# Value products of block-causal attention as pairs of 64 key rows into two banks, with a new table of places

### What does this kernel compute?

```
z = rms(x) @ w_in                      # q, k, v, gate of two groups of 4 heads
o_g = rms(gated linear attention) * silu(r)
s1 = q1 @ k1.T / 8 ; s2 = q2 @ k2.T / 8         # halves of 64
mask = (k_pos // 64) <= (q_pos // 64) ; bias = -slope * |q_pos - k_pos|
p = softmax(s1 + bias) - lam * softmax(s2 + bias)
o_d = rms(p @ v) * (1 - lam_init)               # v: 4 heads x 128
x = x + rms([o_g, o_d] @ w_out)
x = x + rms(relu(rms(x) @ w_up)**2 @ w_down)    # 1024 -> 4096 -> 1024
```

### What does the change do?

The value products of a step with 0 < m < g (neither the first nor the last block of a head's row of blocks) are cut into matmuls of 64 key rows. Rows 0 to 63 go to one bank while rows 64 to 127 go to the other; a second round swaps the banks. The first round stands where the value products stood, the second behind the scores of the next step, with a wait on the new semaphore `pva`. From step to step the order of the two rounds' banks alternates. First and last blocks keep the 128-row matmuls. There are four buffers of exponentials for three. All entries of PLAN are new; of the table the last three kinds are shown. The scratch output of the squares of the first MLP rows goes to other buffers, with waits for them.

```diff
 VW = 130
-NPT = 3
+NPT = 4
...
+def row_steps(steps):
+
+    n_all = len(steps)
+    return [0 < m < g and n + 3 < n_all for n, (gi, h, m, g) in enumerate(steps)]
+
+
+def row_maps(rows):
+
+    out = []
+    for n, r in enumerate(rows):
+        out.append(1 - out[n - 1] if n and rows[n - 1] else 0)
+    return out
...
 PLAN = {
...
-    "FX": [493.3, 508.2, 537.6, 544.6],
-    "FN": [497.7, 528.2, 542.1, 545.1],
-    "FT": [516.6, 529.1, 542.3, 545.1],
...
+    "FX": [494.3, 506.1, 517.7, 529.6],
+    "FN": [495.6, 506.3, 518.1, 530.7],
+    "FT": [496.1, 512.7, 527.7, 541.3],
 }
...
-    PT = [at("PT%d" % i, [128, 2, 512]) for i in range(NPT)]
+    PT = [at("PT%d" % i, [128, 2, 512]) for i in range(3)]
...
+    PT.append(at("PT3", [128, 2, 512], where=cur[0] - 2048))
...
+    in_rows = row_steps(steps)
+    row_map = row_maps(in_rows)
...
                 if n + 2 < NP_:
                     pe.wait_ge(S["exp"], n + 1)
                     scores(pe, n + 2)
+                if n >= 1 and in_rows[n - 1]:
+                    pe.wait_ge(S["pva"], sum(in_rows[:n]))
+                    half_values(pe, n - 1, 1 - row_map[n - 1]).then_inc(S["pv"], 1)
+            elif kind == "PV" and in_rows[o]:
+                pe.wait_ge(S["exp"], o + 1)
+                half_values(pe, o, row_map[o]).then_inc(S["pva"], 1)
             elif kind == "PV":
                 n = o
...
+    def half_values(pe, n, mp):
+
+        gi, h, m, g = steps[n]
+        pt = PT[n % NPT]
+        for t in range(2):
+            for s in range(2):
+                for half in range(2):
+                    qt = half ^ mp
+                    q0 = t * 256 + qt * 128
+                    k0 = 64 * half
+                    ins = pe.matmul(bank[6 + qt][:, s * VW:(s + 1) * VW], lhsT=pt[k0:k0 + 64, s, q0:q0 + 128],
+                                    rhs=Vat(h, 2 * m + t)[k0:k0 + 64, :], start=False, stop=False, skip_group_check=True)
+        return ins
...
                 if i == 0:
                     act.wait_ge(S["adone"], 1)
+                if i == 1:
+                    act.wait_ge(S["sc"], group_last[NG - 2] + 1)
+                if i in (2, 3):
+                    act.wait_ge(S["ftd%d" % (i % 2)], 16)
                 if i >= 4:
                     transposed(act, i)
                     act.wait_ge(S["fxn"], i - 3)
-                junk = fxn[:, :] if i >= 4 else rst[1][:, :].bitcast(BF16)
+                junk = fxn if i >= 4 else fx(i)
```

More of the change, by code:

```diff
@@ L223 @@
 PLAN = {
[L224 to L229, removed]
@@ L230 @@
-    "EPC": [7.6, 19.3, 38.6, 47.6, 58.2, 91.3, 107.3, 121.3, 143.3, 166.1, 182.3, 192.3, 207.3, 229.3, 245.2, 262.1,
-         278.2, 300.7, 320.2, 333.6, 344.1, 377.3, 394.6, 405.2, 420.1, 448.6, 462.7, 474.6, 491.1, 508.6, 535.3,
-         546.6],
-    "EPC2": [8.7, 20.7, 39.3, 54.1, 67.1, 94.3, 107.6, 121.6, 147.1, 166.6, 183.6, 192.7, 213.1, 231.1, 245.6, 262.7,
-         279.3, 306.1, 326.6, 334.7, 345.3, 378.3, 395.3, 405.7, 422.6, 448.6, 463.3, 474.7, 491.2, 509.3, 544.3,
-         546.6],
@@ L236 @@
[L236 to L241, removed]
@@ L242 @@
-    "EPE": [11.6, 25.6, 47.3, 62.1, 79.7, 100.2, 109.6, 128.1, 150.1, 169.6, 189.2, 200.7, 215.7, 238.1, 258.3, 268.2,
[42 rows of a table removed]
[L285 to L291, removed]
-    "FX": [493.3, 508.2, 537.6, 544.6],
-    "FN": [497.7, 528.2, 542.1, 545.1],
-    "FT": [516.6, 529.1, 542.3, 545.1],
+    "EPB": [3.6, 18.1, 29.6, 42.7, 61.3, 79.6, 97.3, 123.1, 141.1, 144.7, 168.1, 184.1, 197.3, 223.2, 232.7, 255.7,
+         266.7, 288.2, 308.7, 329.6, 343.7, 351.1, 379.6, 401.6, 411.6, 432.6, 448.2, 472.3, 484.7, 491.7, 520.3,
+         543.6],
@@ new lines @@
+    "EPB2": [4.6, 19.6, 34.7, 43.1, 64.7, 83.7, 97.7, 123.3, 141.2, 155.1, 168.3, 185.6, 203.1, 223.2, 248.7, 260.6,
+         268.1, 292.7, 314.6, 333.3, 347.6, 356.3, 380.1, 402.1, 414.3, 434.7, 451.7, 472.6, 486.7, 495.6, 526.7,
+         543.6],
+    "EPC": [4.6, 20.1, 39.7, 46.7, 67.3, 86.3, 111.1, 125.6, 142.2, 159.3, 173.1, 190.3, 212.1, 225.6, 251.1, 261.6,
+         273.1, 298.6, 318.6, 336.1, 350.1, 369.2, 382.7, 402.6, 414.6, 442.6, 457.1, 474.2, 488.2, 502.3, 528.6,
+         543.7],
@@ new lines @@
+    "EPC2": [4.6, 20.1, 40.1, 56.1, 71.1, 95.2, 111.1, 128.6, 142.6, 160.3, 176.6, 192.3, 212.2, 225.7, 252.3, 262.3,
+         275.6, 302.2, 327.1, 336.6, 350.6, 373.3, 386.6, 406.3, 415.2, 442.6, 466.1, 474.7, 488.7, 504.7, 538.2,
+         543.7],
+    "EPC3": [8.2, 20.3, 40.6, 59.6, 72.3, 96.6, 112.6, 128.6, 144.2, 162.1, 176.6, 194.7, 212.3, 231.2, 255.6, 265.3,
+         279.2, 308.6, 327.1, 337.3, 350.6, 376.3, 390.2, 406.7, 418.6, 446.2, 466.1, 476.3, 489.7, 505.7, 539.3,
+         545.6],
@@ new lines @@
+    "EPD": [8.7, 20.3, 44.2, 60.1, 72.3, 96.6, 116.3, 128.6, 145.3, 165.3, 177.6, 196.3, 215.2, 231.2, 256.2, 268.3,
+         284.3, 309.6, 327.1, 337.3, 350.7, 377.3, 398.2, 407.3, 419.7, 452.6, 466.6, 476.6, 491.3, 509.3, 543.6,
+         546.6],
+    "EPE": [9.7, 22.3, 46.1, 63.2, 80.7, 100.6, 117.3, 132.2, 146.3, 170.6, 178.6, 200.1, 216.1, 235.1, 259.1, 268.3,
[43 rows of a table added]
+    "SSN": [412.3],
+    "SXN": [417.7],
+    "SPN": [419.2, 419.2, 420.7, 420.7],
+    "SE": [422.1],
+    "SR": [425.3],
+    "SF": [442.2],
@@ L295 @@
+    "SG": [457.6],
+    "FX": [494.3, 506.1, 517.7, 529.6],
+    "FN": [495.6, 506.3, 518.1, 530.7],
+    "FT": [496.1, 512.7, 527.7, 541.3],
 }
@@ L409 @@
     + ["wbn", "wag", "wsum", "wln", "wr", "wy", "xr0", "xr1", "x1st0", "x1st1"]
-    + ["sc", "exp", "pv", "accev", "ep", "epm", "epl", "epr", "eoc"]
+    + ["sc", "exp", "pv", "pva", "accev", "ep", "epm", "epl", "epr", "eoc"]
     + ["prep", "aprep", "pprep", "vone", "ht0", "ht1", "kd0", "kd1"]
```

### Where does the old version spend its time?

How to read it: one execution, slowest core, us unless ns; L and a number is a source line. 1 busy time by engine, 2 the same in 40 slices (tenths; PEclk the granted TensorE clock), 3 DMA queues, 4 the chain that set the end, 5 groups by cost and what they waited for, 6 DMA issues and landing times.

```text
span 2036.4 us, 44769 instructions; the slowest of 8 cores (2027.6 to 2036.4 us)
## 1 busy us (share of the span) xinstructions
PE 1967.8 (97%) x16542; PEld 1089.0 (53%) x16542; DVE 962.8 (47%) x1773; ACT 1166.8 (57%) x2250; POOL 216.4 (11%) x302
## 2 busy tenths in 40 slices
PE   4999999989999999999997999999999999999998
PEld 2666666656666666666553444444444444444444
DVE  3656656654456564647755533333333334243322
ACT  4777777769998889888895323232332323232322
POOL 3333332230001111110000000000000000000000
PEclk9999999999999999999998999999999999999999
DMA  9667755443265565643667531322314040403111
GB/s 294 173 159 167 160 148 148 126 110 50 72 128 115 105 125 95 133 67 106 162 143 166 123 91 54 84 62 52 93 29 117 16 127 4 124 21 88 52 44 43
DMA packets 188448, 212.71 MB, mean 104 GB/s; under 512 B 126096, under 2 KB 146384, under 8 KB 187472
## 3 DMA queue, kind: packets, MB, share of 16 engines
q1 hardware_dynamic: 146384, 174.19, 29.6%
q0 software_dynamic: 41856, 35.66, 13.4%
HBM read 164.39 MB, written 60.49 MB: 110 GB/s over the span
## 4 chain that ended last, share of the span: by engine, by line
PE 93%; DMA 3%; DVE 1%; issue 1%; ACT 1%; SPq 1%; POOL 0%; DVEq 0%; ACTq 0%; POOLq 0%
PE ps L969 22%; PE ps L956 22%; PE ps L943 13%; PE ps L765 11%; PE ps L988 8%; PE ps L858 6%; PE ps L756 6%; DMA s_S32s<-sg 2%; PE ps L993 1%; PE ps L869 1%; PE ps L848 1%; ACT s_PT L1017 0%; DMA x1s<-s_xre 0%; DMA s_xre<-xp 0%; PE ps L892 0%
## 5 line engine op out<-in xcount | busy, mean ns | idle before, releaser
L1017 ACT ACTIVATE s_PT<-ps,s_k_btab 128x1024 bf16<-128x1024 f32 (+1 forms) x544 | 561.1, 1086 | 57.8 <-PE ps L988 43.7
L956 PE MATMUL ps<-s_fT,s_Wup 128*128 128x512 bf16 (+1 forms) x2304 | 454.6, 359 | 17.1 <-DMA s_fT<-s_fxo 15.0
L969 PE MATMUL ps<-s_Wdn,s_upT 128*128 128x512 bf16 (+1 forms) x2112 | 457.3, 379 | 0.0
L956 PEld LDWEIGHTS ps<-s_fT,s_Wup 128*128 128x128 bf16 x2304 | 209.0, 98 | 260.3 <-issue 19.5
L943 PE MATMUL ps<-s_KV,s_PT 128*128 128x130 bf16 x4224 | 336.6, 222 | 6.1 <-DVE s_accS L1470 4.1
L969 PEld LDWEIGHTS ps<-s_Wdn,s_upT 128*128 128x128 bf16 (+1 forms) x2112 | 207.3, 98 | 248.2
L1172 ACT ACTIVATE s_rst<-ps 128x512 f32<-128x512 f32 (+1 forms) x288 | 158.6, 556 | 286.0 <-PE ps L956 279.2
L943 PEld LDWEIGHTS ps<-s_KV,s_PT 128*128 128x128 bf16 x4224 | 253.5, 98 | 108.3 <-issue 90.4
L1533 DVE TENSOR_TENSOR s_upT<-s_rst 128x512 bf16<-128x512 f32 (+1 forms) x288 | 182.7, 639 | 247.6 <-ACT s_rst L1172 246.7
L765 PE MATMUL ps<-s_Win,s_hT 128*128 128x512 bf16 (+1 forms) x1056 | 245.8, 381 | 3.4 <-ACT s_Win L1032 2.0
L1186 ACT ACTIVATE s_rst<-ps 128x512 f32<-128x512 f32 (+1 forms) x66 | 39.4, 597 | 330.0 <-PE ps L969 330.0
(11 more groups left out here) (167 smaller groups left out, 1670.8 us busy)
## 6 DMA issues: line engine op xcount, KB each, us to landing
s_xin<-xp SPq DMA_DIRECT2D x32, 512.0 KB, 4.2
s_x1r<-x1s SPq DMA_DIRECT2D x32, 512.0 KB, 5.2
s_xres<-x1s SPq DMA_DIRECT2D x32, 512.0 KB, 5.0
yp<-s_yf SPq DMA_DIRECT2D x32, 512.0 KB, 2.9
s_wst<-win SPq DMA_DIRECT2D x5, 2048.0 KB, 27.5
s_xre<-xp SPq DMA_DIRECT2D x19, 512.0 KB, 5.9
x1s<-s_xre SPq DMA_DIRECT2D x19, 512.0 KB, 4.4
kp<-s_kf SPq DMA_DIRECT2D x32, 256.0 KB, 4.7
```

What stands on the lines that cost most here:

```text
L956: ins = pe.matmul(bank[b][:, 0:ntk], lhsT=Wup[:, kc, c_ * 128:(c_ + 1) * 128], rhs=fT[gp % 2][:, kc, 0:ntk], start=kc == 0, stop=kc == 7, ...
L969: ins = pe.matmul(bank[b][0:nt, :], lhsT=upT[:, c_, kk * 128:kk * 128 + nt], rhs=Wdn[c_ // 8][:, c_ % 8, n * 512:(n + 1) * 512], start=c_ ...
L1017: act.activation(out=PT[n % NPT][:, :, 0:w], in_=ps[:, 2 + 2 * sl:4 + 2 * sl, 0:w], func=AF.Exp, bias=C["btab"][:, bi:bi + 1], scale=0.125 ...
```

### How fast was the old version?

| | |
|---|---|
| time, median of 3 runs | 2043.48 us (2040.54 to 2252.49) |
| profiled execution | 2037.89 us |
| its span, core 5 | 2036.4 us (cores 2027.6 to 2036.4) |
| TensorE busy | 1967.8 us (97%) |
| ScalarE busy | 1166.8 us (57%) |
| VectorE busy | 962.8 us (47%) |
| exponentials (L1017) | 544, 561.1 us busy, mean 1086 ns |
| value matmuls (L943) | 4224, 336.6 us busy, mean 222 ns |
| score matmuls (L988) | 2176, 212.8 us busy, mean 273 ns |
| chain that ended last | PE 93%, DMA 3% |

### What was predicted before the run?

The prediction took TensorE to bound the attention steps: 44 us less 6 for issuing gives 38, less 3 for ScalarE 35, plus 10 behind attention is 45 us off 2043.5, so 1998 us, range 1974 to 2032.

### Faster or slower?

The edit cost 1.4% of the run time.

The changed kernel took 2070.24 us (median of 4 runs, 2065.72 to 2071.47), the kernel before 2042.01 us beside it. The ratio is 1.0143 with a 95% interval of 1.0115 to 1.0171, so it is slower by 1.4%, some 28 us. The profiled execution has a span of 2068.5 us on core 6 (cores 2047.9 to 2068.5; before 2027.6 to 2036.4).

The account below looks back on a forecast made before the run.

Parts of the forecast that it names:

- TensorE bounds the stage: In the 544 attention steps TensorE is busy 98.39 of 100 us, so its saved time shortens the stage until ScalarE fills.
- 0.03 us a step for issuing: In inner attention steps sixteen half matmuls cost 0.03 us more to issue than eight whole; 190 steps lose 6 us.
- halves into two banks run side by side: In inner value products, halves overlap as the scores' pairs do; otherwise 420 steps add 185 us, about 2150 us.
- about 0.11 us is lost at each change between 64-row and 128-row work: In a bare attention step two changes between 64-row and 128-row work cost about 0.22 us, 0.11 each.
- a bare step falls from 0.89 to 0.69 us, and 230 of them do: Inner attention steps without an output-projection piece have no change of kind: 230 x 0.19 = 44 us saved.
- the forecast had 35: Attention stage gain: 38 us from inner steps, less 3 us because ScalarE's idle time can't all be used.
- the end of attention gives 10 us: Behind attention, TensorE's 15.03 us wait for transposed first MLP rows shrinks by 10 us as new places bring them forward.
- the nearest way to the other side is ScalarE's pace: In attention ScalarE's pace eats most of the gain, giving 2030 us; no chance of its own was given.

### Why was the prediction wrong?

The forecast was 1998 us, 45 us faster; the kernel became 28 us slower. The main cause is that TensorE, with the inner value products cut into halves, runs out of instructions. Its instructions come in blocks of 16 KB, 256 of them, over the same DMA engines as the data. In the attention stage the changed kernel stood 15.8 times for a block and 30.2 us in all (mean of the cores), the kernel before 1.1 times and 1.8 us. With whole rows put back in every step and all else of the change kept, the stalls were 3.6 us and the kernel took 2053.4 us for 2070.2; with the halves kept and three quarters of most loads of cached keys and values left out, 16.1 us and 2052.6 us. The 28.4 us of added stalls are most of the 33.2 us by which the stage grew.

The Trainium skill, Runtime: NRT & Kernel Launch, section Instruction fetch mechanics, says that instructions are refilled in blocks of 16 KiB, 256 instructions, by a DMA queue that the sequencer drives; the trace agrees, with 258.6 records of TensorE a packet. It also calls the cost of crossing a block boundary mostly hidden. That holds for the kernel before, with 1.8 us in 656, and not for the changed one, with 30.2 in 689; here the measurement decides.

Point by point:

- That TensorE bounds the stage: right before the change, 98.39 of 100 us busy. It was no longer so after it, 92.19, because of waits for instructions. This is the step that failed first: the forecast charged the twice as many value instructions with 0.03 us a step for issuing and put their supply at nothing, and took each microsecond of busy time saved for one off the kernel. Measured were 30.2 us of stalls. 256 instructions lasted 9.3 us in the median before and 6.4 after, while the block needed next landed 4.3 us in, in a tenth of the cases over 6.6 us, and was usable about 1.4 us later.
- That halves into two banks run side by side: right. Sixteen halves took 0.46 us, as eight whole matmuls had been reckoned at 0.44 and the halves at 0.47.
- That about 0.11 us is lost at each change between 64-row and 128-row work: right. The Trainium skill, TensorEngine Tiling (Array Packing), section Key Properties, says that changing the tiling mode drains TensorE, and the trace agrees: scores and values took 0.886 us a bare step with two changes, and 0.678 us with none (the first in the kernel before, 0.325 and 0.561; the second with both rounds of halves sent to the same banks and no wait between them, 0.22 and 0.46).
- That a bare step falls from 0.89 to 0.69 us, and 230 of them do: partly wrong, this term was mis-sized. On core 1, 194 steps had nothing but sixteen halves between one set of scores and the next. The 113 of them with other work ahead of their scores took 0.69 us in the median, as forecast; the 81 with scores directly behind a first round took 0.78. There the second round waits on the semaphore `pva` until the first is done, and the 0.22 us of scores between them are too short to hide it: they took 0.32. The forecast took this wait as free. Some 240 sets of scores stand so, also in steps that carry other work. With the second round sent to the same banks and the wait gone, the stage was 22 us shorter (666.8 for 689.2) and the kernel took 2050.1 us. So 194 x 0.20 = 38 us were saved and the wait took 22 back, which leaves 16 where 44 were forecast.
- Left out: the corrections of last blocks pay 5 us. They are 128-row work and now stand between scores and halves, 0.33 us for 0.23 in some 50 steps.
- Left out: the granted clock. The stage had 30.3 us at half clock, before 11.5. Matmuls took nearly twice as long there (sixteen halves 0.84 us for 0.46), so 18.8 us more of it cost about 9 us, by estimate.
- Left out: what the new places cost by themselves. With whole rows in every step they lengthened the stage by 13.7 us. They suit the halves, which took 2090.1 us at the old places and 2070.2 at the new ones.
- That the end of attention gives 10 us: nearly right, 8 us. The gap of 18.1 us between the last value product and the first MLP matmul became 2.3 us, and 7.8 us are waited behind it for the last tiles' epilogue.
- That the nearest way to the other side is ScalarE's pace: wrong. ScalarE was less busy, 85.89 of 100 us for 89.72, and waited for scores.

Together, by these estimates: 16 us saved, less 5 for the corrections and 9 for the clock, leave 2. TensorE's busy time in the stage fell by 2.9 us (643.2 to 640.3), where the forecast had 35. That the two are so close is partly luck: with whole rows the new places had 6.4 us more of busy time than the old ones, which isn't in the sum. Stalls added 28.4 us and other idle time 7.7: 33.2 us. The end gave 8 back, which leaves the 25 us by which the spans grew.

What stays open: with each value matmul of the kernel before cut into two of 65 columns there were as many instructions in whole rows, and only 7.3 us of stalls. Its blocks landed sooner (3.2 us for 4.3) and its 256 instructions lasted a little longer (6.8 us for 6.4). Why they landed sooner isn't shown, so it isn't separated how far the pace and how far the 64-row pairs as such make the blocks late. Also not taken apart is how the 7.7 us of other idle time divide.

### What carries over to other kernels?

Cutting matmuls into pairs of half the rows saved the changes of kind here but doubled their instructions, so count how long 256 instructions of TensorE last and when the next block lands: here 9.3 us (median over the stage) cost 2 us of stalls and 6.4 us cost 30, in a stage where data kept the DMA engines about half busy. The number of instructions alone doesn't decide: as many in whole rows, at 6.8 us, cost 7 us. Before such a change, look in the trace for gaps under "issue" inside runs of matmuls that have no wait, and whether weight loads stop with them; the kernel before had about one a core, which can be a sign that the supply is near its limit. A wait between two rounds that swap banks cost 0.10 us where only 0.22 us of scores stood between them.

### What did the runs show of the hardware?

- TensorE resumed 1.2 to 1.6 us after the landing of the 16 KB block it stood for, and always at one place of the 256 instructions. The transfer itself took 0.96 to 1.02 us in the median of every kernel, so the late blocks were late in starting.
- The blocks depend on other traffic: with the halves kept and 22 MB of reads left out (142.37 MB for 164.39), 8.0 stalls for 15.8.
- A stall can bring a second loss: 39 of the 126 stalls of the changed kernel, most of them among the longer ones, were followed by a granted clock of 0.5, and 87 were not. On core 1 TensorE stood from 773.4 to 775.7, and the granted clock of the next microseconds was (columns: busy us and matmuls of TensorE, granted clock, DMA share, GB/s):

```profile
774.00:775.00 1.00, 0.00 (x0) 0.98 0.99 389
775.00:776.00 1.00, 0.28 (x6) 0.50 0.65 262
776.00:777.00 1.00, 1.00 (x10) 0.50 0.08 33
777.00:778.00 1.00, 1.00 (x13) 0.50 0.54 37
```

  That is 1.2 GHz for 2.4 while the engine is fully busy again. On core 6 the same halves that take 0.46 us took 0.84 behind its stall of 3.2 us (1110.06 to 1110.90):

```profile
1110.06 1.05 PE L1031 MATMUL ps<-s_KV,s_PT 64*128 64x130 bf16 x16
1110.90 0.63 PE L1012 MATMUL ps<-s_qT,s_KV 64*128 64x256 bf16 x4
```

- Sixteen 128-row matmuls of 65 columns took 0.60 us until the next kind, eight of 130 columns 0.56: doubling the instructions of a value product cost only 0.05 us of issue.
